# Combining two experts' rows by products with diagonal matrices on TensorE instead of two VectorE passes and a transpose

## The chip, the cores and the metric

The kernel runs on one core of one Trainium2 chip. The metric is the device time of one execution in microseconds (us); lower is better. Engines are named as in the profile: PE is TensorE (PEld its weight loads), DVE is VectorE, ACT is ScalarE, POOL is GpSimd, SP is SyncE.

## What is computed

Four transformer layers on 1024 tokens of 1024 channels, all in float32: two of a first block (convolution, attention, Fourier mixing) and two of a second block, each of which ends in a mixture of experts. Only the end of that mixture matters here:

```python
# moe_ffn: every token has two experts (top 2 in its group), with two weights
gate = g_w * jax.nn.softmax(top_v, axis=-1)
...
yb = lax.map(expert_block, (xb, block_e)).reshape(n_rows, d)      # rows sorted by expert
return jnp.zeros_like(h).at[row_tok].add(yb * row_w[:, None])     # two weighted rows per token
# second_block
lat = lat + g2 * moe_ffn(...)                                     # g2: one gate per channel
```

So out[token] = w0 * y[row0(token)] + w1 * y[row1(token)], and the residual stream x gets g2 times that.

## The kernel before

The program is one long sequence of stages, closed one after another on all engines (`close(name)`, line 136: every engine drains, adds one to a semaphore and waits until all have). The residual stream x stays in SBUF with the channels on the partitions (`x_l`, 8 slabs of 128 channels by 1024 tokens). The experts work on blocks of 64 tokens; ScalarE's queue stores their rows to the DRAM tensor `y_tok`, one row of 1024 channels per assignment.

The stages `m0_sum` and `m1_sum` (one for each layer with experts) then combine the rows. They go over KT = 8 tiles of 128 tokens. For tile i:

- `sum_pool` (line 1954): GpSimd issues two indirect DMAs, each of which gathers one row of `y_tok` for each of the 128 tokens (128 x 1024 float32, 512 KB) into `y_g`. There are two pairs of buffers, so from the third tile on it first waits for `m_cc`, the sum of tile i-2. `m_cg[i % 2]` counts the landings.
- `sum_dve` (line 1963): VectorE waits for both landings, multiplies the first row by its weight (line 1970, into `y_s`) and adds the second times its weight (line 1971, counts `m_cc`). Then it applies the previous tile: it waits for `m_ct`, and for each of the 8 slabs of channels reads PSUM, multiplies by the gate and adds to `x_l` (line 1979, 8 instructions of 128 x 128; the last counts `m_cx`).
- `sum_pe` (line 1984): TensorE waits for `m_cc`, turns `y_s` into 8 blocks of 128 channels by 128 tokens with 8 transposes (line 1991), and counts `m_ct`. The two PSUM areas alternate, so it also waits for `m_cx` of tile i-2.

Nothing else runs in these stages; before and after them stand a closing of all engines, the blocks of the experts and a norm.

Of the kernel before, what the change touches and what calls it, by code (L numbers as in the profile page):

```python
# [19 lines left out]
ALU = mybir.AluOpType  # L20
# [3 lines left out]
P = 128  # L24
D = 1024
KT = D // P
# [42 lines left out]
def program(nc, t):  # L69

    with ExitStack() as ctx:
        def sem(name):
            return ctx.enter_context(nc.semaphore(name))
# [6 lines left out]
        def mem(at, *dims, n=P):  # L80
            size = int(np.prod(dims))
            a = arena[0:n, at:at + size]
            if len(dims) == 2:
                return a.rearrange("p (a b) -> p a b", a=dims[0])
            if len(dims) == 3:
                return a.rearrange("p (a b c) -> p a b c", a=dims[0], b=dims[1])
            return a

        def bank(i, n=1):
            return banks[:, i * 512:(i + n) * 512]  # L90

        XT, HT, HC, YT, YC, XC, RING, KEEP = 0, 8192, 16384, 18432, 26624, 28672, 30720, 38912
# [15 lines left out]
        moe_w = mem(at, 2, KT); at += 2 * KT  # L108
# [9 lines left out]
        def c(name, n=P):  # L118
            a, m = CONST[name]
            return cst[0:n, a:a + m]  # L120

        ident, ones, eps = c("ident"), c("ones"), c("eps")
# [1205 lines left out]
        for qb in range(8):  # L1328
            for ct in range(4):
# [3 lines left out]
                n = 256 + 128 * len(near)  # L1333
# [238 lines left out]
        y_sb = mem(HT + 4 * D, 2, 512)  # L1572

        y_g = mem(HT, 4, D)
        y_s = mem(HT + 4 * D, 2, D)


        (m_ld, m_lg, m_tt, m_te, m_gx, m_ex, m_mk, m_rk, m_nb, m_pb, m_cc, m_ct, m_cx) = (
# [4 lines left out]
        m_cg = [sem("moe_cg0"), sem("moe_cg1")]  # L1583

        class Moe:
# [368 lines left out]
            def sum_pool(self, g):  # L1954
                for i in range(KT):
                    if i >= 2:
                        g.wait_ge(m_cc, KT * self.l + i - 1)
                    for a in range(2):
                        g.indirect_dma_start(y_g[:, 2 * (i % 2) + a], None, t["y_tok"],  # L1959
                                             bass.IndirectOffsetOnAxis(ap=moe_i[:, a, i:i + 1], axis=0)  # L1960
                                             ).then_inc(m_cg[i % 2], 16)

            def sum_dve(self, d, link):
                l = self.l
                for i in range(KT + 1):
                    if i < KT:
                        d.wait_ge(m_cg[i % 2], 32 * (KT // 2 * l + i // 2 + 1))  # L1967
                        if i >= 2:
                            d.wait_ge(m_ct, KT * l + i - 1)
                        link(d.tensor_scalar(y_s[:, i % 2], y_g[:, 2 * (i % 2)], moe_w[:, 0, i:i + 1], None, ALU.mult))  # L1970
                        d.scalar_tensor_tensor(out=y_s[:, i % 2], in0=y_g[:, 2 * (i % 2) + 1],  # L1971
                                               scalar=moe_w[:, 1, i:i + 1], in1=y_s[:, i % 2], op0=ALU.mult,
                                               op1=ALU.add).then_inc(m_cc, 1)
                    if i:
                        d.wait_ge(m_ct, KT * l + i)
                        b = bank(2 * ((i - 1) % 2), 2)
                        for k in range(KT):
                            x = x_l[:, k, 128 * (i - 1):128 * i]
                            last = d.scalar_tensor_tensor(out=x, in0=b[:, 128 * k:128 * k + 128],  # L1979
                                                          scalar=mod[f"l{l}"][:, 40 + k, 0:1], in1=x,  # L1980
                                                          op0=ALU.mult, op1=ALU.add)
                        last.then_inc(m_cx, 1)

            def sum_pe(self, pe):
                for i in range(KT):
                    pe.wait_ge(m_cc, KT * self.l + i + 1)
                    if i >= 2:
                        pe.wait_ge(m_cx, KT * self.l + i - 1)
                    b = bank(2 * (i % 2), 2)
                    for k in range(KT):  # L1990
                        last = pe.transpose(b[:, 128 * k:128 * k + 128], y_s[:, i % 2, 128 * k:128 * k + 128], ident)
                    last.then_inc(m_ct, 1)

        M = [Moe(0), Moe(1)]
# [492 lines left out]
```

## Time and profile before

| | us |
|---|---|
| time, median of 3 runs | 4849.47 (4845.53 to 4854.19) |
| the profiled execution, time | 4849.11 |
| the profiled execution, span in the trace | 4847.3 |
| PE busy | 4139.2 (85% of the span) |
| DVE busy | 1374.9 (28%) |
| POOL busy | 122.2 (3%) |

The span lacks 1.8 us of the execution's time. The busy shares are averages over 37 stages with different limits and say little about a stage that takes 1% of the span, so the stretch of the two sum stages is to be read by itself: who is busy there, at what clock, what each instruction waits for, and what the chain of waits consists of. The page prints the clock that TensorE was granted in tenths of full speed; the windows print it as a fraction, 1.00 for 2.4 GHz and 0.50 for 1.2 GHz.

### The profile page before, as it was taken

To read this page: it belongs to the slowest core of one execution; us is meant where nothing else is said; L and a number is where in the kernel's file an instruction comes from. 1 tells how busy PE (TensorE), PEld (TensorE's weight loads), DVE (VectorE), ACT (ScalarE), POOL (GpSimd) and SP (SyncE) were. 2 spreads that over 40 slices of the span, in tenths; PEclk is the share of its full clock that TensorE was granted. 3 is DMA by queue.
4 is the path that set the end of the run, shared out by engine and by line. 5 is a ranking of instruction groups with operands and counts; after the bars stand their busy time and mean duration, and the time that the engine had idled before them with its cause. 6 is when DMAs were issued, how large, how long until landed. Compare 5 with 4: busy or idle time off the path is not lost. (4 is left out here: it accounts for less than half of the span.)

```text
span 4847.3 us, 50194 instructions
## 1 busy us (share of the span) xinstructions
PE 4139.2 (85%) x19522; PEld 2040.5 (42%) x19523; DVE 1374.9 (28%) x2566; ACT 915.1 (19%) x1948; POOL 122.2 (3%) x199
## 2 busy tenths in 40 slices
PE   5997888997899889979787879998689966988985
PEld 2565664553444554435464333332234433322322
DVE  1576665112001662130454211110220033111104
ACT  2013543002001331040242211111020002111112
POOL 0000000000000000000000000000100000000001
PEclk8998999998999999989998889998799988999997
DMA  6201222001110000001140088789800001999694
GB/s 268 94 18 67 91 100 84 35 18 43 47 52 35 1 1 26 35 18 52 71 158 7 14 370 326 287 310 410 355 20 35 35 18 69 379 416 383 254 397 168
DMA packets 78943, 674.60 MB, mean 139 GB/s; under 512 B 9536, under 2 KB 11400, under 8 KB 44224
## 3 DMA queue, kind: packets, MB, share of 16 engines
q1 hardware_dynamic: 42000, 570.11, 29.0%
q0 software_dynamic: 18128, 67.77, 4.0%
q10 hardware_dynamic: 18656, 34.49, 2.0%
q8 instruction: 115, 1.88, 0.2%
q14 instruction: 44, 0.36, 0.0%
HBM read 617.27 MB, written 55.05 MB: 139 GB/s over the span
## 5 line engine op out<-in xcount | busy, mean ns | idle before, releaser
L237 PE MATMUL banks<-arena 128*128 128x512 f32 (+2 forms) x4544 | 1754.5, 549 | 130.4 <-ACTq L136 75.8
L237 PEld LDWEIGHTS banks<-arena 128*128 128x128 f32 x4544 | 844.7, 192 | 1038.3 <-issue 896.1
L1877 PE MATMUL banks<-arena 128*64 128x512 f32 x3136 | 739.5, 628 | 135.5 <-DMA arena<-in_w_gu 133.2
L1877 PEld LDWEIGHTS banks<-arena 128*64 128x64 f32 x3136 | 232.6, 145 | 633.5 <-issue 461.4
L1894 PE MATMUL banks<-arena 128*64 128x512 f32 x1568 | 347.3, 595 | 0.0
L1157 PE MATMUL banks<-arena 128*64 128x128 f32 x1952 | 157.8, 285 | 83.9 <-DVE arena L1170 44.4
L583 DVE SCALAR_TENSOR_TENSOR arena<-arena 128x1024 f32<-128x1024 f32 x240 | 195.9, 878 | 0.2 <-DVEq L136 0.2
L515 ACT ACTIVATE arena<-arena 128x512 f32<-128x512 f32 (+1 forms) x152 | 74.7, 580 | 639.6 <-DVEq L136 639.5
L1894 PEld LDWEIGHTS banks<-arena 128*64 128x64 f32 x1568 | 108.1, 137 | 204.2 <-issue 204.2
L1947 DVE COPY arena<-banks 128x256 f32<-128x256 f32 x98 | 41.1, 419 | 499.0 <-PE banks L1884 499.0
L279 DVE SCALAR_TENSOR_TENSOR arena<-banks,arena 128x512 f32<-128x512 f32 (+1 forms) x72 | 51.9, 721 | 425.4 <-PE banks L237 425.4
L1923 ACT ACTIVATE arena<-banks 128x256 f32<-128x256 f32 x98 | 37.7, 384 | 667.9 <-PE banks L1877 667.9
L1157 PEld LDWEIGHTS banks<-arena 128*64 128x64 f32 x1952 | 101.8, 136 | 136.6 <-ACT arena L1170 71.6
L277 DVE COPY arena<-banks 128x512 f32<-128x512 f32 (+2 forms) x57 | 30.8, 540 | 443.0 <-PE banks L237 442.7
L535 PE MATMUL banks<-arena 128*128 128x512 f32 (+1 forms) x304 | 128.8, 584 | 28.1 <-ACT arena L515 23.3
L1137 PE MATMUL banks<-arena 128*128 128x128 f32 x976 | 150.3, 285 | 0.6 <-ACT arena L1259 0.6
L1088 PE MATMUL banks<-arena 64*128 64x256 f32 (+2 forms) x768 | 130.7, 471 | 23.3 <-ACT arena L1259 15.9
L885 PE MATMUL banks<-arena 128*128 128x128 f32 x800 | 110.7, 287 | 34.4 <-DVE arena L976 34.4
L1203 DVE TENSOR_REDUCE arena<-banks 128x1 f32<-128x1024 f32 (+3 forms) x144 | 135.3, 940 | 13.2 <-PE banks L1088 9.5
L1259 ACT ACTIVATE arena<-banks,arena 128x1024 f32<-128x1024 f32 (+3 forms) x144 | 135.4, 940 | 10.4 <-DVE arena L1205 9.5
L1943 DVE TENSOR_TENSOR arena<-arena,banks 128x256 f32<-128x256 f32 x98 | 40.7, 416 | 326.6 <-ACT arena L1923 326.6
L249 ACT ACTIVATE arena<-banks 128x512 f32<-128x512 f32 (+1 forms) x43 | 24.1, 560 | 563.9 <-PE banks L237 563.9
(274 smaller groups left out, 3235.3 us busy)
## 6 DMA issues: line engine op xcount, KB each, us to landing
arena<-in_w_gu SPq DMA_DIRECT2D x132, 2048.0 KB, 12.9
arena<-in_w_dn SPq DMA_DIRECT2D x66, 2048.0 KB, 11.9
arena<-in_w_ada SPq DMA_DIRECT2D x24, 2048.0 KB, 7.3
y_tok<-arena ACTq DMA_DIRECT2D x196, 128.0 KB, 8.8
y_tok<-arena POOLq DMA_DIRECT2D x1, 16384.0 KB, 44.9
arena<-in_ab_w_ada SPq DMA_DIRECT2D x6, 2048.0 KB, 8.8
arena<-in_cd_w_ada SPq DMA_DIRECT2D x6, 2048.0 KB, 7.3
arena<-in_cd_w_in SPq DMA_DIRECT2D x6, 2048.0 KB, 7.2
```

What stands on the lines that cost most here:

```text
L237: last = pe.matmul(bank(g % 8)[:, 0:n], lhsT, rhs, start=k == 0, stop=k == KT - 1)
L515: a.activation(h_of[w_][:, k, t0:t0 + n], x_of[w_][:, k, t0:t0 + n], ACT.Square).then_inc(nrm_sq, 1)
L535: last = pe.matmul(bank(i)[:, 0:n], ones, h_of[w_][:, k, t0:t0 + n], start=k == 0, stop=k == KT - 1)
L583: d.scalar_tensor_tensor(out=out, in0=src, scalar=wt, in1=out, op0=ALU.mult, op1=ALU.add).then_inc(conv_n, 1)
L885: last = pe.matmul(bank(7)[:, 0:V.shape[1]], self.PT[0:K, g % self.n_pt, 128 * j:128 * j + 128], V, start=g == mine[0] and j == 0, stop=g ...
L1088: ins = pe.matmul(banks[:, c0:c0 + k.shape[1]], q, k, start=True, stop=True)
L1137: ins = pe.transpose(self.tbank(g)[:, 128 * j:128 * j + 128], self.P[u % 2][s_][:, c0:c0 + P], ident)
L1157: ins = pe.matmul(bank(7)[64 * s_:64 * s_ + 64, 0:128], V, self.PT[g % len(self.PT)][:, 128 * j:128 * j + 128], start=g == mine[0] and j < ...
L1203: link(d.tensor_reduce(st[:, s_:s_ + 1], sc[:, 0:un["n"]], X_AXIS, ALU.max))
L1259: a.activation(self.P[i % 2][s_][:, 0:un["n"]], self.scores(s_)[:, 0:un["n"]], ACT.Exp, bias=st[:, 2 + s_:3 + s_], scale=un["scale"][s_][0 ...
L1877: last = pe.matmul(bank(2 + s_)[64 * h:64 * h + 64, :], xbT[:, k, 64 * s_:64 * s_ + 64], w_gu[s_][:, k, h], start=k == 0, stop=k == KT - 1 ...
L1894: last = pe.matmul(bank(6 + s_)[64 * h:64 * h + 64, :], hidT[:, s_, ch % 2, 64 * (ch // 2):64 * (ch // 2) + 64], w_dn[s_][:, ch, 512 * h:5 ...
```

## The change

The weights, the sum and the turn become matrix products. With the gathered rows Y_a (128 tokens by 1024 channels, a = 0, 1) and the diagonal matrix W_a of the tile's weights, a block of 128 channels of the turned sum is Y_0[:, block]^T W_0 + Y_1[:, block]^T W_1: two float32 matrix products that accumulate in PSUM. VectorE forms W_a from the identity (128 x 128) instead of touching the rows; TensorE has 16 products for each tile instead of 8 transposes and itself waits for the landings; GpSimd's wait moves from the sum on VectorE to the products on TensorE. The application of the gate stays.

```diff
-        y_s = mem(HT + 4 * D, 2, D)
+        y_w = mem(HT + 4 * D, 4, P).rearrange("p (a b) n -> p a b n", a=2)
...
             def sum_pool(self, g):
                 for i in range(KT):
                     if i >= 2:
-                        g.wait_ge(m_cc, KT * self.l + i - 1)
+                        g.wait_ge(m_ct, KT * self.l + i - 1)
...
                 for i in range(KT + 1):
                     if i < KT:
-                        d.wait_ge(m_cg[i % 2], 32 * (KT // 2 * l + i // 2 + 1))
                         if i >= 2:
                             d.wait_ge(m_ct, KT * l + i - 1)
-                        link(d.tensor_scalar(y_s[:, i % 2], y_g[:, 2 * (i % 2)], moe_w[:, 0, i:i + 1], None, ALU.mult))
-                        d.scalar_tensor_tensor(out=y_s[:, i % 2], in0=y_g[:, 2 * (i % 2) + 1],
-                                               scalar=moe_w[:, 1, i:i + 1], in1=y_s[:, i % 2], op0=ALU.mult,
-                                               op1=ALU.add).then_inc(m_cc, 1)
+                        for a in range(2):
+                            last = d.tensor_scalar(y_w[:, i % 2, a], ident, moe_w[:, a, i:i + 1], None, ALU.mult)
+                        last.then_inc(m_cc, 1)
...
             def sum_pe(self, pe):
                 for i in range(KT):
+                    pe.wait_ge(m_cg[i % 2], 32 * (KT // 2 * self.l + i // 2 + 1))
                     pe.wait_ge(m_cc, KT * self.l + i + 1)
                     if i >= 2:
                         pe.wait_ge(m_cx, KT * self.l + i - 1)
                     b = bank(2 * (i % 2), 2)
                     for k in range(KT):
-                        last = pe.transpose(b[:, 128 * k:128 * k + 128], y_s[:, i % 2, 128 * k:128 * k + 128], ident)
+                        for a in range(2):
+                            last = pe.matmul(b[:, 128 * k:128 * k + 128],
+                                             y_g[:, 2 * (i % 2) + a, 128 * k:128 * k + 128], y_w[:, i % 2, a],
+                                             start=a == 0, stop=a == 1)
                     last.then_inc(m_ct, 1)
```

## Rows read from the trace of the kernel before

**Rows 1.** Windows, both sum stages: busy us (instructions) by engine, clock, DMA share, GB/s
```profile
3477.98:3522.93 44.95, 15.72 (x64) 12.55 (x64) 32.66 (x80) 0.00 (x1) 16.30 (x16) 0.50 0.58 187
4762.64:4807.29 44.65, 15.72 (x64) 12.55 (x64) 32.67 (x80) 0.00 (x1) 16.01 (x16) 0.51 0.59 188
```
**Rows 2.** Chain of waits, second sum stage: start us, us, what
```profile
4763.89 5.08 DMA arena<-y_tok,arena
...
4769.08 0.76 DVE arena L1970
...
4771.16 0.26 issue
4771.42 0.94 POOL arena L1959
4772.36 0.30 issue
4772.67 5.49 DMA arena<-y_tok,arena
...
4789.87 0.26 issue
...
4791.37 5.46 DMA arena<-y_tok,arena
```
**Rows 3.** Timeline, second sum stage: start us, us, engine, line, instructions, [idle before <-releaser]
```profile
4772.17 0.76 DVE L1970 TENSOR_SCALAR arena<-arena 128x1024 f32<-128x1024 f32 x1 [1.02 <-DMA arena<-y_tok,arena]
...
4780.31 1.97 PE L1991 MATMUL banks<-arena 128*128 128x128 f32 x8 [4.05 <-DVE arena L1971]
...
4802.90 4.31 DVE L1979 SCALAR_TENSOR_TENSOR arena<-banks,arena 128x128 f32<-128x128 f32 x16
...
4803.04 1.97 PE L1991 MATMUL banks<-arena 128*128 128x128 f32 x8 [2.08 <-DVE arena L1971]
```
**Rows 4.** Timeline, an attention stage: 6 transposes (L877), 6 products (L885), twice
```profile
1556.29 1.54 PE L877 MATMUL banks<-arena 128*128 128x128 f32 x6
...
1558.18 2.93 PE L885 MATMUL banks<-arena 128*128 128x128 f32 x12 [0.35 <-DVE arena L976]
...
1564.34 1.60 PE L885 MATMUL banks<-arena 128*128 128x128 f32 x12 [0.56 <-DVE arena L976]
```
**Rows 5.** Windows, PE alone, there: window, us, busy (records), clock, DMA share, GB/s
```profile
1559.00:1560.00 1.00, 1.00 (x6) 0.50 0.00 0
1563.00:1564.00 1.00, 0.78 (x6) 1.00 0.00 0
```
**Rows 6.** Windows, PE alone, idle stretches among the experts' products, same columns
```profile
2874.70:2878.10 3.40, 0.00 (x0) 1.00 1.02 429
2878.10:2879.40 1.30, 1.24 (x6) 1.00 0.98 416
2879.40:2882.90 3.50, 3.50 (x10) 0.51 1.00 425
2826.40:2827.60 1.20, 0.00 (x0) 1.00 1.02 416
2827.70:2831.30 3.60, 3.60 (x16) 1.00 1.03 434
```
**Rows 7.** Windows, PE alone, transposes of line 1630 in a row, same columns
```profile
2782.30:2787.10 4.80, 4.80 (x24) 0.50 0.21 84
2787.20:2788.40 1.20, 1.20 (x11) 0.96 0.65 266
```
**Rows 8.** Issues of line 1959 in the second sum stage: time to landing
```profile
DMA to landing us min/median/max: 4.3/5.3/6.0
```
**Rows 9.** Groups of instructions, DVE, one small operation from SBUF: xcount | busy, mean ns
```profile
L705 DVE TENSOR_SCALAR arena<-arena 128x128 f32<-128x128 f32 x1 | 0.3, 288 | 1.8 <-ACTq L136 1.8
```
**Rows 10.** Timeline, the norm behind the first sum stage
```profile
3523.70 16.10 PE L535 MATMUL banks<-arena 128*128 128x512 f32 x32 [3.06 <-POOLq L136]
...
3528.05 0.19 PEld L535 LDWEIGHTS banks<-arena 128*128 128x128 f32 x1 [0.47 <-ACT arena L515]
```

## The prediction

> **What bounds the kernel now.** The page gives TensorE 85% of the span, but the change touches only the two sum stages, so I read those alone. First the windows [rows 1]: each stage lasts 45 us, about 1% of the span; VectorE is busy for 32.7 us of it, TensorE for 15.7 us and at half clock (1.2 GHz), and the DMA engines are 58% busy at 187 GB/s. Nobody is full. So the second view is the chain of waits [rows 2]. It is a ring with four links: a pair of gathers lands; VectorE makes the weighted sum (4769.08 to 4771.16, 2.08 us, of which line 1970 takes 0.76); 0.26 us later GpSimd may issue the next pair for that buffer; the second of the pair lands some 7 us after the sum ended. From the chain, end of the sum to the next landing: 4771.16 to 4778.16 (7.00) is the first of three and 4789.87 to 4796.83 (6.96) the last, and all three have a mean of 7.15 us. With the sum that makes a turn of 9.3 us for each buffer pair; two pairs share it, and so two tiles pass in each turn. The third view, the timeline [rows 3], shows that TensorE isn't in the ring: its 8 transposes take 1.97 us of a turn, it waits 2 to 4 us for each tile, and only the last tile's transposes and application of the gate stand open at the end (4803.04 to 4807.2). The application (16 in 4.31 us, 2.15 us a tile) isn't in the ring either, as a rule. Whoever reads a gathered buffer last holds the ring. That is what the change alters: the reader was VectorE for 2.08 us and becomes TensorE.
>
> **Removed.** Lines 1970 and 1971, 2.08 us for each of 16 tiles, 33 us of VectorE. Only their share in the ring counts: one sum per turn. Gone also are 8 transposes a tile, which cost the ring nothing; the last 1.97 us of each stage is replaced below.
>
> **Added, on TensorE.** 16 float32 products of 128x128 by 128x128 for each tile, each with its own weights (the gathered rows are the stationary side). The trace has this very shape in an attention stage [rows 4]: 6 blocks of probabilities are turned by 6 records of line 877 and multiplied in 12 records of line 885, so a float32 product leaves two records where a transpose leaves one. A record that isn't the last costs (2.93 - 0.43) / 11 = 0.227 us at half clock and (1.60 - 0.275) / 11 = 0.120 us at full clock, where 0.43 and 0.275 us are the modelled lengths of the last one; the windows there confirm the two clocks [rows 5]. A tile has 32 such records: T = 31 x 0.227 + 0.43 = 7.5 us at half clock and 31 x 0.120 + 0.28 = 4.0 us at full clock. Both are longer than the 2.08 us that they replace in the ring.
>
> The Trainium skill has a rule against the change here: in "TensorE: Matmul & The Clock Gate", section Terms, transpose mode is said to be four times faster for FP32. The rows say 2.1 times by transpose (0.454 against 0.22 us at half clock), since the weight loads don't grow fourfold. By the page the sum would be the third rival's.
>
> **Added, elsewhere.** Two small operations of VectorE a tile to form the diagonals. The nearest row is 0.29 us for 128x128 from SBUF [rows 9]; 0.76 us for eight times the size [rows 2] is a ceiling. The first two pairs are formed while the first gathers are in flight (the first of these takes 5.1 us from its issue to its landing [rows 2]), later ones while a tile's products run; VectorE then has about 2.15 + 0.6 = 2.8 us of work in a half turn of 5 to 6 us. Nothing on the path. Behind their wait (the products of tile i-2) stands the gate of tile i-1, which needs later products anyway. Queued behind TensorE's new wait for the landings is only TensorE's own next tile. GpSimd's moved wait holds only the gathers.
>
> **The clock decides the size.** TensorE has nothing to do before the first landing, so the first tile starts at half clock. How long it stays there: 3.4 to 4 us of continuous work in two rows (line 535 starts at 3523.7 and its weight loads have their short form (0.19 us) from 3528.05 on [rows 10]; 2879.4 to 2882.9 [rows 6]); transposes took 4.8 us [rows 7]. With 4 us: 17.6 records in the first 4.0 us, 14.4 more in 1.7, and the tail: T0 = 6.0 us. Later, two tiles run back to back (the odd pair has landed by then), and a turn of T + 7.15 + 0.05 = 11.2 us leaves 11.2 - 8.0 = 3.2 us idle. After 3.4 us idle the clock did fall, 1.3 us into the new work, and stayed down for 3.5 us; after 1.2 us idle it held [rows 6]. 3.2 us lies near the first. A stay of 3.4 us at half clock costs 3.4 x (1 - 0.120/0.227) = 1.6 us, so a turn is 11.2 us (clock holds) to 12.8 us (falls each time, in the tile that holds the ring). I take 12.0.
>
> In favour of a high clock the skill's same page, section Part 4, says that transposes don't count as work for the clock, so that turning them into products would itself raise it and the sum would be that of a held clock. Line 1630's transposes did raise it, at 2787.1 [rows 7]; the half clock before comes from the gaps, and the gaps remain. I give the rule no weight.
>
> **The sum, on the second stage.** Landing of the first pair at 4769.05, unchanged. Tile 0 ends at 4775.1; the pair for tile 2 lands 7.2 later, 4782.3 (the second pair lands at 4772.1 [rows 3], hidden under tile 0). Two turns of 12.0: tile 6 starts at 4806.3. Tiles 6 and 7: 64 records, 7.9 us, and half a clock loss of 1.0: 4815.2. Last gate as before, 2.2 us after the last product (4805.0 to 4807.2 [rows 3]): 4817.4. Before it was 4807.2, so +10.2 us a stage. The first stage has the same shape and length (44.95 against 44.65 us [rows 1]): +20.4 for both. Behind them: the norm starts with TensorE at half clock after 3.06 us idle [rows 10]; whether the clock now survives that is open, and nothing is taken for it. From the profiled execution, 4849.1 + 20.4 = 4869.5 us (it lies 0.4 us under the median, so that is +20.0 on the median, 0.4%). With the clock held throughout: tile 6 starts at 4782.3 + 22.4 = 4804.7, the gate ends at 4814.8, +7.6 a stage, 4864.3. Fallen every turn: 4782.3 + 25.6 + 9.5 + 2.2 = 4819.6, +12.4, 4873.9. Gathers vary by 0.5 us a turn, 3 turns and 2 stages: 3 us either way. The likeliest case's own range is 4861 to 4877.
>
> **Rivals.**
> 1. *Half clock all through.* TensorE needs 7.3 us a tile, 14.6 us for two, as long as the ring (7.5 + 7.2), so it runs without a pause and the stage is TensorE's: 4769.05 + 58.3 + 2.2 = 4829.6, +22.4 a stage, 4893.9. For it: both stages stand at 0.50 now. Against it: unbroken work raised the clock in each row above. Partial forms lie between 4877 and 4894.
> 2. *Not slower: the gathers land sooner.* At present two pairs are in flight at a spacing of 3 to 4 us; slower readers space them out, each could have the DMA engines to itself, and the shortest landing was 4.3 us where the median is 5.3 [rows 8]. Release to landing is then 0.26 + 0.95 + 0.30 + 4.3 = 5.8 us instead of 7.15. Place: the ring's DMA link. With a held clock: 4775.1 + 5.85 = 4780.9, two turns of 9.9, 7.9, 2.2: 4810.8, +3.6 a stage, 4856.3, within 0.2%. It decides from 6.2 us release to landing downwards (7.6 - 4.85 = 2.8 us saved by three turns a stage). Even then a turn (9.9) is over 9.3, so a true gain would need under 5.3 us, which no row has.
> 3. *Products cost four times a transpose.* 16 x 4 x 0.246 = 15.8 us a tile, 126 us a stage: 4769.05 + 126 + 2.2 = 4897.3, +90 a stage, 5029. Line 885 speaks against it.
>
> **How the numbers follow.** Forecast with the clock held or falling 0.72; half clock, in full or in large part, 0.11; sooner landings 0.12, of which 0.10 end within 0.2%; four times 0.01; anything else, a gain among it, 0.04, split between faster and same. A measurement of this kernel can tell about 0.2%, 9.7 us, from no change. Faster 0.02, same 0.12, slower 0.86. The range leaves out the pure half clock and the shortest landings: 4858 to 4888.
>
> **What would show each step.** Line 1991 with 512 records of 0.12 or 0.227 us pitch in place of 128; tile 0 of 6 us; GpSimd's waits released by TensorE, turns of 11 to 13 us on the chain with TensorE in it for 4 to 6 us; VectorE busy about 22 us a stage instead of 33, waiting for TensorE; stages of 52 to 58 us; the granted clock between 0.6 and 1.0 there. Wrong it would be if landings took under 6 us from the release, if the pitch at full clock was not 0.12 us, or if the clock stayed at 0.50 under work without gaps.

## The result, and the profile after

The changed kernel takes 4865.49 us (median of 8 runs, 4855.72 to 4870.31) where the kernel before takes 4848.22 us (8 runs): the ratio, estimated from the single runs and not from the two medians, is 1.0033, with a 95% interval of 1.0022 to 1.0044. It is slower by 17 us. The profiled execution has a span of 4861.5 us; before it was 4847.3.

The two sum stages, in the same windows as [rows 1], from the first gather's issue to the first instruction of the norm behind. The columns are length, busy us (instructions) of PE, PEld, DVE, ACT and POOL, granted clock, DMA share, GB/s:

```profile
3471.31:3531.07 59.76, 41.04 (x256) 40.31 (x256) 20.30 (x80) 0.00 (x0) 15.11 (x16) 0.73 0.43 141
4767.06:4821.48 54.42, 35.71 (x256) 34.97 (x256) 20.27 (x80) 0.00 (x0) 15.10 (x16) 0.81 0.47 155
```

VectorE lost 12 us of work in each stage and TensorE gained 20 to 25; the stages grew by 14.8 and 9.8 us, and the gathers run at a lower rate because they are asked for later. TensorE is busy for two thirds of a stage, so it isn't simply full. The chain of waits of the second stage (start us, us, what) shows the ring of [rows 2] with another engine in it:

```profile
4768.31 5.41 DMA arena<-y_tok,arena
...
4773.81 5.50 PE banks L1991 x32
4779.31 0.26 issue
4779.57 0.94 POOL arena L1959
4780.51 0.30 issue
4780.81 5.21 DMA arena<-y_tok,arena
...
4786.06 3.85 PE banks L1991 x32
...
4791.42 5.43 DMA arena<-y_tok,arena
...
4796.90 5.48 PE banks L1991 x32
...
4803.88 5.09 DMA arena<-y_tok,arena
...
4809.01 10.21 PE banks L1991 x64
4819.22 0.03 issue
4819.24 0.35 DVE arena L1977
```

Where VectorE held a pair for 2.08 us, TensorE holds it for 3.85 to 5.50 us in this stage. From the release to the next tile's start it is 6.75, 6.98 and 6.63 us (4779.31 to 4786.06, 4789.92 to 4796.90, 4802.38 to 4809.01), so turns are 12.25, 10.84 and 12.11 us instead of 9.3. The tail, two tiles of products without a pause, is now on the chain too. The timeline of TensorE alone in the first stage (start us, us, instructions, [idle before <-releaser]) is a worse case of the same:

```profile
3477.88 10.14 PE L1991 MATMUL banks<-arena 128*128 128x128 f32 x64 [10.85 <-DMA arena<-y_tok,arena]
3491.31 10.27 PE L1991 MATMUL banks<-arena 128*128 128x128 f32 x64 [3.29 <-DMA arena<-y_tok,arena]
3504.96 10.27 PE L1991 MATMUL banks<-arena 128*128 128x128 f32 x64 [3.38 <-DMA arena<-y_tok,arena]
3518.43 10.36 PE L1991 MATMUL banks<-arena 128*128 128x128 f32 x64 [3.20 <-DMA arena<-y_tok,arena]
```

Four pairs of tiles of 64 records each, pauses of 3.2 to 3.4 us, turns of 13.4 to 13.7 us. And windows with PE alone, around one pause of the first stage and one of the second, tell why a pair takes 10.3 us here and 7.4 or 9.0 there (columns: length, busy us (records), granted clock, DMA share, GB/s):

```profile
3488.10:3491.20 3.10, 0.00 (x0) 0.89 0.90 272
3491.30:3497.10 5.80, 5.79 (x27) 0.50 0.37 136
3497.20:3501.50 4.30, 4.30 (x39) 0.98 0.34 90
4793.50:4796.80 3.30, 0.00 (x0) 1.00 0.85 289
4797.80:4801.10 3.30, 3.30 (x18) 0.50 0.36 135
```

In the first stage the clock fell within the pause and stayed down for 5.8 us of unbroken work; in the second it fell about a microsecond into the work and stayed down for 3.3 us.

### The profile page after: what moved, and what is told of

Its sections match the earlier page's. It is cut to its first block and busy times, and to the rows that moved or that the text cites. A ratio compares the mean times of both kernels' runs of the same rounds, so it can differ in the third digit from the quotient of the medians.

```text
span 4861.5 us, 50950 instructions
## 1 busy us (share of the span) xinstructions
PE 4167.5 (86%) x19906; PEld 2082.7 (43%) x19907; DVE 1350.9 (28%) x2566; ACT 914.4 (19%) x1948; POOL 119.9 (2%) x199
## 5 line engine op out<-in xcount | busy, mean ns | idle before, releaser
L1203 DVE TENSOR_REDUCE arena<-banks 128x1 f32<-128x1024 f32 (+3 forms) x144 | 135.4, 940 | 13.7 <-PE banks L1088 10.1
L885 PE MATMUL banks<-arena 128*128 128x128 f32 x800 | 109.4, 285 | 34.4 <-DVE arena L976 34.4
L1259 ACT ACTIVATE arena<-banks,arena 128x1024 f32<-128x1024 f32 (+3 forms) x144 | 135.3, 940 | 10.4 <-DVE arena L1205 9.5
L1943 DVE TENSOR_TENSOR arena<-arena,banks 128x256 f32<-128x256 f32 x98 | 40.7, 416 | 326.0 <-ACT arena L1923 326.0
## 6 DMA issues: line engine op xcount, KB each, us to landing
arena<-in_w_gu SPq DMA_DIRECT2D x132, 2048.0 KB, 13.5
y_tok<-arena POOLq DMA_DIRECT2D x1, 16384.0 KB, 44.8
```

The source lines that it names most:

```text
L885: last = pe.matmul(bank(7)[:, 0:V.shape[1]], self.PT[0:K, g % self.n_pt, 128 * j:128 * j + 128], V, start=g == mine[0] and j == 0, stop=g ...
L1203: link(d.tensor_reduce(st[:, s_:s_ + 1], sc[:, 0:un["n"]], X_AXIS, ALU.max))
L1259: a.activation(self.P[i % 2][s_][:, 0:un["n"]], self.scores(s_)[:, 0:un["n"]], ACT.Exp, bias=st[:, 2 + s_:3 + s_], scale=un["scale"][s_][0 ...
```

## The experiments

The theory: the ring sets the stage. A turn is the time for which a pair of buffers is held plus about 6.8 us from release to landing; the hold grew from 2.08 us to TensorE's 3.9 us at full clock and 5.5 to 6.7 with a stretch at half clock. The rivals: TensorE's amount of work is the bound; the clock only accompanies the loss; part of it lies in other stages. All kernels side by side; "sum of stages" is from one profiled execution each, measured as above (before: 44.95 + 44.65 = 89.6 us), "time" is the difference of the medians to the kernel before on the same chip:

| kernel | first, second sum stage, us | sum of stages to before | time to before, us | ratio (95%) |
|---|---|---|---|---|
| after | 59.8, 54.4 | +24.6 | +17.3 | 1.0033 (1.0022 to 1.0044) |
| after again | 56.8, 57.9 | +25.1 | +22.8 | 1.0038 (1.0025 to 1.0052) |
| before, later release | 50.8, 51.3 | +12.6 | +13.7 | 1.0026 (1.0015 to 1.0036) |
| after, half the products | 46.6, 46.0 | +3.0 | +1.6 | 1.0002 (0.9993 to 1.0011) |
| after, pauses filled | 49.2, 48.8 | +8.4 | +4.9 | 1.0010 (1.0001 to 1.0019) |
| before, pauses filled | 44.9, 44.8 | +0.1 | +0.0 | 0.9997 (0.9988 to 1.0006) |
| after, release by halves | 46.9, 48.5 | +5.8 | +0.9 | 1.0007 (0.9998 to 1.0016) |
| before, four pairs | 40.4, 40.7 | -8.5 | -9.6 | 0.9981 (0.9971 to 0.9991) |
| after, four pairs | 39.5, 40.2 | -9.9 | -15.3 | 0.9967 (0.9958 to 0.9977) |
| after, four pairs, clock raised | 38.3, 37.8 | -13.5 | -17.3 | 0.9967 (0.9953 to 0.9980) |

### The change again

The file of the changed kernel, unchanged.

> The kernel after, unchanged, on the same chip as the others: how far its two sum stages differ from run to run (59.8 and 54.4 us in the first profile). Theory (they differ only by the pauses after which the clock fell, 0 to 3 us each): both stages between 52 and 60 us, time 4860 to 4870. Rival (part of the loss or gain lies in other stages): the stages repeat and the rest moves.

Measured: 4868.47 us against 4845.65. Its stages were 56.8 and 57.9 us: all within 52 to 60, and their sum (114.7 us) is that of the first profile (114.2). The pairs took 10.25, 10.29, 8.75 and 9.04 us in the first stage and 9.08, 9.04, 10.31 and 10.27 in the second, again the steps of the clock. The rest of the program (span less the two stages) is 4754.2 us here, 4747.3 in the first profile and 4757.7 before; over all eleven traces it lies between 4745 and 4758. Most of that scatter has nothing to do with the change: the first gather of the first sum stage, ahead of which all versions are alike, starts anywhere from 3466.9 to 3479.0 us. So a single span can't be trusted to 10 us. A stage of the change moves by up to 3.5 us with the clock (the second: 54.4 and 57.9), and the sum of the two repeated within 0.5 us: the loss is in the two stages.

### Only the later release

```diff
--- the kernel before
-                        g.wait_ge(m_cc, KT * self.l + i - 1)
+                        g.wait_ge(m_ct, KT * self.l + i - 1)
```

> The kernel before with one line of the change: GpSimd waits for the transposes of tile i-2 (m_ct) instead of for its sum on VectorE (m_cc). No product, no diagonal. Ring theory (the time from a pair's landing to its release, plus some 6.9 us from release to the next landing, sets a turn of two tiles): the buffer is held for sum 2.08 + 0.13 + transposes 1.95 us instead of 2.08, a turn is 11.2 instead of 9.35 us, three turns a stage and two stages make +11 us: 4859. Rival (the loss is TensorE's amount of work in products, and where the release stands matters little): no change, 4848.

Measured: 4859.39 against 4845.65 us, +6 us a stage, with the arithmetic of before untouched. The timeline of its first stage shows GpSimd released by TensorE's transposes:

```profile
3487.36 1.28 DVE L1971 SCALAR_TENSOR_TENSOR arena<-arena 128x1024 f32<-128x1024 f32 x1
3488.57 2.15 DVE L1979 SCALAR_TENSOR_TENSOR arena<-banks,arena 128x128 f32<-128x128 f32 x8
3488.70 1.97 PE L1991 MATMUL banks<-arena 128*128 128x128 f32 x8 [6.25 <-DVE arena L1971]
...
3490.95 1.25 POOL L1959 DMA_INDIRECT arena<-y_tok,arena  x1 [5.96 <-PE banks L1991]
...
3497.92 0.75 DVE L1970 TENSOR_SCALAR arena<-arena 128x1024 f32<-128x1024 f32 x1 [3.15 <-DMA arena<-y_tok,arena]
```

The sum ended at 3488.64, the release came at 3490.7: 2 us later, a turn of 11.3 us (3486.57 to 3497.92) instead of 9.3. That is the ring by itself: half the loss of the change can be had without a single product.

The stages grew by 12.6 us, not by the expected 11, because the way from release to landing was long too: 7.26 us on average (7.19, 7.10 and 7.48 in the chain of the second stage), where 6.9 was expected and the change has 6.79. Most of the difference is GpSimd's issue of a gather. It takes 0.94 us, and longer when one of VectorE's passes over 1024 elements (lines 1970 and 1971) runs beside it, and the landing comes later by about as much. In the kernel before this hits the second gather of a released pair, in this run the first one above all, and in the change, which has no such passes, neither. From the timelines of the second stage, two lines before and one after the change:

```profile
4781.78 1.33 POOL L1959 DMA_INDIRECT arena<-y_tok,arena  x1 [0.30 <-issue]
4782.25 0.74 DVE L1970 TENSOR_SCALAR arena<-arena 128x1024 f32<-128x1024 f32 x1
...
4791.42 0.94 POOL L1959 DMA_INDIRECT arena<-y_tok,arena  x1 [0.30 <-issue]
```

and from the chains, the first line before, the other two in this run:

```profile
4781.78 5.98 DMA arena<-y_tok,arena
...
4773.30 1.35 POOL arena L1959
...
4774.96 5.27 DMA arena<-y_tok,arena
```

Over the six released pairs of both stages, the second gather's issue takes 1.29 us before and 0.94 us after the change, and it lands 5.66 and 5.27 us after its issue began. The first gather's issue takes 0.94 us before and 1.25 us in this run, and it lands after 4.32 and 4.66 us.

### Half the products

```diff
--- the kernel after
-                        for a in range(2):
+                        for a in range(1):
...
-                                             start=a == 0, stop=a == 1)
+                                             start=True, stop=True)
```

> The kernel after with the product of the first expert's rows alone (8 products a tile; the second expert's row is gathered but left out of the sum). Ring theory: TensorE holds a pair for 16 records, 3.6 us at half clock, where it will mostly stay; turn 3.6 + 6.8 = 10.4 us; from the first landing to the end 3 x 10.4 + 7.2 + 2.2 = 40.6 us against 38.2 before, so +2.4 us a stage, 4853. Rival (TensorE's work is the bound of the stage): its work halves, 8 x 3.6 = 29 us + 2.2, and the stage falls below the one before by 7 us, 4834.

Measured: 4847.27 against 4845.65 us; the stages are 1.7 and 1.3 us longer than before. The expectation of the theory was +2.4 a stage, that of the rival -7. Halving TensorE's work took 11 us off a stage, but not to below the one before: with 16 records a tile TensorE is idle half of the stage, and the turn (10.2 to 10.8 us) is still longer than 9.3 us. TensorE's amount of work isn't the bound; it is the hold.

### TensorE's pauses filled

```diff
--- the kernel after
                 for i in range(KT):
+                    if i % 2 == 0:
+                        for _ in range(3 if i else 5):
+                            pe.matmul(bank(4), ident, cst[:, 0:512], start=True, stop=True)
                     pe.wait_ge(m_cg[i % 2], 32 * (KT // 2 * self.l + i // 2 + 1))
```

> The kernel after with TensorE's idle time filled: five products of constants (128x128 by 128x512) ahead of the first tile and three ahead of tiles 2, 4 and 6, into a PSUM bank that nobody reads. If the half clock after each 3.2 us pause costs what the after trace shows: every tile takes 3.6 us, a turn is 3.6 + 6.8 = 10.4 us, from first landing to end 3 x 10.4 + 7.2 + 2.2 = 40.6 us instead of 57.4 - 6.8 = some 50: 4853, 12 us under the kernel after, granted clock 1.00 from the second product on. Rival (the clock is an accompaniment, the hold and the landings would be as long anyway): as after, 4865.

Measured: 4850.56 against 4845.65 us, where the unchanged file of the change, on the same chip, took 4868.47: 18 us came back from products that compute nothing. The second stage in the timeline (L1994 are the tiles' products):

```profile
4761.11 7.41 PE L1994 MATMUL banks<-arena 128*128 128x128 f32 x64 [0.65 <-DMA arena<-y_tok,arena]
...
4768.36 2.74 PE L1986 MATMUL banks<-arena 128*128 128x512 f32 x6
...
4772.20 7.41 PE L1994 MATMUL banks<-arena 128*128 128x128 f32 x64 [1.10 <-DMA arena<-y_tok,arena]
...
4782.83 7.50 PE L1994 MATMUL banks<-arena 128*128 128x128 f32 x64 [0.64 <-DMA arena<-y_tok,arena]
...
4793.46 7.48 PE L1994 MATMUL banks<-arena 128*128 128x128 f32 x64 [0.54 <-DMA arena<-y_tok,arena]
```

Every pair takes 7.4 to 7.5 us, the granted clock over the stage is 0.97, and the turns are 11.09, 10.63 and 10.63 us. What is left against before, +8.4 us for both stages, is in the main the longer hold at full clock (in the second stage the three turns take 32.4 us where they took 27.8); the other 16 to 17 us of the change's stages are the half clock, after pauses and in the first tile.

### The same filling in the kernel before

```diff
--- the kernel before
                 for i in range(KT):
+                    for _ in range(2 if i else 6):
+                        pe.matmul(bank(4), ident, cst[:, 0:512], start=True, stop=True)
                     pe.wait_ge(m_cc, KT * self.l + i + 1)
```

> The kernel before with products of constants (128x128 by 128x512) on TensorE, six ahead of the first tile's transposes and two ahead of each other tile's, so that its clock is high and the transposes take 1 us instead of 2. Ring theory: TensorE isn't in the ring before, so the clock is worth nothing there except at the end (the last tile's transposes, 1 us a stage): 4845 to 4847. Rival (the half clock in these stages costs time by itself): -1 us a tile, 16 tiles, 4831.

Measured: 4847.26 against 4847.25 us, stages of 44.89 and 44.81 us. Twelve of the sixteen groups of transposes now took 1.04 to 1.1 us instead of 1.97, and nothing came of it, not even the 1 us a stage that was expected at the end: the last tile's transposes (4803.04 to 4805.01 in [rows 3]) lie beside VectorE's gate of the tile before and not ahead of it. The half clock is worth something only where TensorE is in the ring, which is what the change brought about.

### Release by halves

```diff
--- the kernel after
-                    if i >= 2:
-                        g.wait_ge(m_ct, KT * self.l + i - 1)
                     for a in range(2):
+                        if i >= 2:
+                            g.wait_ge((m_c0, m_ct)[a], KT * self.l + i - 1)
...
-                    for k in range(KT):
-                        for a in range(2):
+                    for a in range(2):
+                        for k in range(KT):
...
-                                             start=a == 0, stop=a == 1)
-                    last.then_inc(m_ct, 1)
+                                             start=a == 0 and k % 4 == 0, stop=a == 1, skip_group_check=True)
+                        last.then_inc((m_c0, m_ct)[a], 1)
```

> The kernel after with the two products of a tile in another order: all eight of the first expert, then all eight of the second (accumulating in PSUM), and a semaphore after each half, so that GpSimd issues the first gather of the next pair when the first buffer is free, half a hold (1.8 to 3.6 us) sooner. TensorE's work is the same. Ring theory: the second gather is then issued right at the end of the hold and not one issue (1.25 us) behind the first, turn 11.7 to 13.4 less 1.25; three turns, two stages: -7.5 us against the kernel after, 4858, and a little more where the shorter pause keeps the clock up. Rival (TensorE's amount of work sets the stage): no change, 4866 to 4868.

Measured: 4848.17 against 4847.25 us, and stages that are 19 us shorter than the change's in all, where 7.5 us were expected. The direction is the ring's; the size is the clock's. Six turns that are 1.25 us shorter give the expected 7.5; the other 11 us go with the clock (granted 0.90 and 0.85 over the stages instead of 0.73 and 0.81; the two parts weren't measured apart). Pauses shrank from 3.3 us to 2 us and less, and after those the clock mostly held. Windows of PE alone in the second stage:

```profile
4768.70:4770.80 2.10, 0.09 (x1) 1.00 0.78 246
4770.80:4778.10 7.30, 7.29 (x64) 1.00 0.67 198
4778.20:4780.10 1.90, 0.02 (x1) 1.00 0.89 282
4780.20:4789.20 9.00, 9.00 (x64) 0.81 0.57 194
```

One pause of 2 us left the clock up, the next didn't; the first stage's pauses of 2.0 and 1.8 us both left it up. The expectation treated the clock as a little extra, but each fall lengthens a pair of tiles from 7.4 us to 9.0 or 10.3, so a shorter pause can be worth 1.6 to 2.9 us on top of itself.

### Four pairs of buffers, in both kernels

```diff
--- both (b_four with m_cc for m_ct)
-        y_g = mem(HT, 4, D)
+        y_g = mem(YT, 8, D)
...
-        m_cg = [sem("moe_cg0"), sem("moe_cg1")]
+        m_cg = [sem(f"moe_cg{i}") for i in range(4)]
...
-                    if i >= 2:
-                        g.wait_ge(m_ct, KT * self.l + i - 1)
+                    if i >= 4:
+                        g.wait_ge(m_ct, KT * self.l + i - 3)
...
```

What is left out are the places that pick a buffer or a semaphore by i % 2 and now do so by i % 4.

> The kernel after with four pairs of gather buffers (in the idle weight slot) and a semaphore for each: GpSimd waits only from tile 4 on, for tile i-4. Ring theory: the ring is open, TensorE works without a pause: first tile 5.5 us, seven of 3.6, last gate 2.2: 32.7 us from the first landing, against 38.2 before; -5.5 us a stage, 4837. Rival (the gathers' rate is the bound: 8 pairs of 1 MB at some 250 GB/s, 4.2 us a pair): 6.8 + 29 + 5.8, about the stage of before, 4846 to 4848. Rival (the product costs what it costs and more buffers don't matter): 4865.

> The kernel before with the same four pairs of gather buffers. Ring theory: VectorE becomes the bound with 0.75 + 1.28 + 2.15 = 4.15 us a tile, 7 x 4.15 + 2.08 + 2.1 + 2.2 = 35.4 us from the first landing against 38.2: -2.8 us a stage, 4842.5, and 5 us over the kernel after with four pairs, so that the change becomes a gain once the ring is open. Rival (gathers' rate is the bound): both four-pair kernels alike.

Measured: the change with four pairs 4831.6, the kernel before with four pairs 4837.38, against 4846.93 us. The ring is gone in both. For the change TensorE runs all 256 records in one stretch, and for the kernel before VectorE has no gap (4.05 us a tile); the chain of waits of the first kernel, second stage, and the timeline of the second one's end:

```profile
4758.57 5.39 DMA arena<-y_tok,arena
4763.96 0.09 issue
4764.05 31.25 PE banks L1991 x256
4795.30 0.02 issue
4795.32 0.35 DVE arena L1977
```

```profile
4785.12 0.74 DVE L1970 TENSOR_SCALAR arena<-arena 128x1024 f32<-128x1024 f32 x1
4785.90 1.28 DVE L1971 SCALAR_TENSOR_TENSOR arena<-arena 128x1024 f32<-128x1024 f32 x1
4787.10 2.15 DVE L1979 SCALAR_TENSOR_TENSOR arena<-banks,arena 128x128 f32<-128x128 f32 x8
...
4789.18 0.74 DVE L1970 TENSOR_SCALAR arena<-arena 128x1024 f32<-128x1024 f32 x1
```

The rate of the gathers doesn't bind at 3.6 us a tile. The gain of the kernel before, 8.5 us over both stages, was expected at 5.6: the sum had the last transposes on the path, which lie beside the gate of the tile before. Which of the two is faster is less clear than the medians look. The stages differ by 1.4 us in all (79.7 against 81.1), the intervals overlap, and TensorE loses to a start at half clock (the 256 records take 30.5 and 31.2 us, and 28.8 in the next kernel) about half of what it wins by 3.57 against 4.05 us a tile.

```diff
--- the kernel after with four pairs
+                for _ in range(5):
+                    pe.matmul(bank(4), ident, cst[:, 0:512], start=True, stop=True)
                 for i in range(KT):
```

> The kernel after with four pairs and five products of constants ahead of the first tile, into a PSUM bank that nobody reads, so that TensorE starts the first tile at full clock. Theory: 8 x 3.6 + 2.2 = 31 us from the first landing, -7 us a stage against before, 4834, 3 us under four pairs alone. Rival (by then the gathers bind): equal to four pairs alone.

Measured: 4829.62 against 4846.93 us, ratio 0.9967 (0.9953 to 0.9980), stages of 38.3 and 37.8 us: 3.6 us less than without the five products, by the stages; in the medians the 2 us can't be told from nothing. This is the fastest version tried, 17 us under the kernel before and some 35 under the change; of the 6.8 us a stage that it gains, 5 come with the four pairs. What the products themselves bring is to be read against the kernel before with four pairs: 5.0 us in the stages, from one profiled execution each, while the intervals of the two ratios still overlap.

## Why the prediction was right

It forecast 4869.5 us, +20.0 on the median; measured was +17.3 and, again, +22.8. The mechanism is the one that it named; that the size came out so near is in part luck, since errors of opposite sign met. By its steps:

- **The ring, and that the reader's hold is what the change alters:** shown, by the later release alone (+12.6 us in the stages with no product), by half the products and by four pairs.
- **The products' price:** two records each, as read from the attention stage. A tile at full clock takes 3.57 us from one tile's end to the next (32 records, 0.112 each), 3.85 us alone; the prediction had 0.120 and 4.0. It had spread the longer start of the first record over the other eleven: by the starts of single records the pitch of line 885 is 0.213 us at half clock and 0.112 us at full clock, just as in the change. The window 3491.30:3497.10 tells the same: 27 records had started in it, where a pitch of 0.227 us gives 25. A tile wholly at half clock never occurred.
- **From release to landing:** 7.15 + 0.05 us were taken, 6.79 us measured (mean of the three in the chain). This isn't the second rival, gathers that land sooner because they are spaced out: the 0.36 us are GpSimd's shorter issue of the second gather, as shown under the later release. First gathers, whose issue takes 0.94 us in both kernels, landed after 4.32 us before and after 4.33 us now. The shortest landing of [rows 8], 4.3 us, on which that rival was built, is a first gather's; the ring waits for the second (5.1 us or more here).
- **The clock:** the step that was mis-sized. It took the stay at half clock after a pause as 3.4 us, and one pause in two as harmless. Of the 12 pauses of 3.1 to 3.4 us in the two traces of the change, 11 were followed by a fall and a pair of 8.75 us or more, and the clock stayed down for 2.9 to 3.4 us of work in four cases and for 5.9 to 6.2 us in seven. Turns were 12.6 us on average in the first trace (13.43, 13.65, 13.47; 12.25, 10.84, 12.11), not 12.0. The first tile took 5.5 us (4773.81 to 4779.31) in the second stage, and 6.7 us in a stage of the other trace; 6.0 was predicted, from a start at half clock of up to 4 us, where [rows 10] go to 4.35 (3523.70 to 3528.05). Of the signs that it named, two were too narrow for this: one stage took 59.8 us (52 to 58 named), and turns went from 10.8 to 13.7 us (11 to 13 named).
- **The sum of a stage:** +14.8 and +9.8 us, again +11.9 and +13.3, mean +12.4 against +10.2 predicted. The terms that were too long (hold, landing) hid part of the one that was too short (clock). With the clock held throughout it had +7.6 a stage with a slow first tile; filled pauses give +4.2 with a fast first tile.
- **The rest of the program:** nothing was taken for it. It scatters by some 13 us between executions, so +24.6 in the stages of one execution can stand beside +17.3 in the medians. But scatter may not be all of it: in the seven runs that combine the rows by products the medians lie 1.4 to 7.3 us under what their stages say, in the three that combine them on VectorE within 1.1 us of it. Whether the rest of the program gives some of the loss back was not followed further. For the stages alone the forecast of +20.4 was 4 to 5 us short.
- **Two readings that were off:** the 8 transposes take 1.97 us a tile, so 3.9 us of a turn of two tiles; and the last tile's transposes don't stand open at the end ([rows 3]: they end at 4805.0, the gate of the tile before at about the same time). Neither entered the sum.
- **Half clock all through:** no; 0.73 and 0.81 over the stages. **Four times a transpose:** no. The Trainium skill ("TensorE: Matmul & The Clock Gate", section Terms) has the transpose mode four times faster for FP32; product against transpose is 2 x 0.112 against (1.04 - 0.27) / 7 = 0.11 us a block at full clock, 2 times, and here the measurement decides.
- **Transposes and the clock:** the same page of the Trainium skill, section Part 4, says transposes don't engage the full clock. The kernel before with filled pauses had them at 1.04 us for eight, at full clock, but behind products; [rows 7] is the case that speaks against it: the clock rose at 2787.1, after 4.8 us of transposes alone, though a few small products ended just before those (2781.3 to 2782.3). For this change it made no difference: products had their clock fall all the same.
- **VectorE's small operations and the gate:** hidden, as said; two diagonals take 0.47 us.

## What to carry to other kernels

When a step moves to a faster or freer engine, ask how long that engine will hold the buffers it reads, not how busy it is: with two buffers in a ring, every microsecond of hold is a microsecond of each turn, while the freed engine's time by itself is worth nothing. The cheap remedy is to open the ring (more buffers, or release by parts) before moving work; with four pairs the same change no longer costs, and together with a raised clock it is the fastest version here. Look too at what the work that goes away was slowing down: without VectorE's long passes GpSimd's issues, a link of the ring, became 0.35 us shorter. And where TensorE enters a chain with pauses of some 3 us, cost its work at half clock for a good part, or fill the pauses.

## What the runs showed of the hardware

- After pauses of 3.1 to 3.4 us the granted clock fell to 1.2 GHz in 11 cases of 12, sometimes only after a microsecond of new work, and stayed down for two lengths, 2.9 to 3.4 us of work (4797.8 to 4801.1) or 5.9 to 6.2 us (3491.3 to 3497.3), under the same unbroken products. Pairs of tiles came in steps accordingly: 7.4, 8.8 to 9.1 and 10.1 to 10.4 us.
- Pauses of 2 us were on the edge: of four pauses of 1.8 to 2.0 us in the run with release by halves, three left the clock up, and one was followed by 9.0 us of work at 0.81.
- A float32 product of 128x128 by 128x128 with its own weights leaves two records of 0.112 us pitch at full clock and 0.213 us at half clock.
- GpSimd's issue of an indirect gather takes 0.94 us, but up to 1.35 us (1.71 at most, in the kernel before with four pairs and with filled pauses) when VectorE's passes over 1024 elements run beside it (1.25 us at 3490.95 above, 0.939 to 0.947 us for all 32 in the change). It lies in the ring, and the landing moves with it.
